# Eight of sixteen modulation additions in the chain over the chunks, instead of four

## The chip, the cores and the metric

The kernel runs on one core of one Trainium2 chip. The metric is the device time of one execution in microseconds; the time of a kernel is the median of its runs.

## The reference

Two residual layers of a streaming encoder run over 256 positions of width 2048. Layer 0 mixes over time with a delta-rule state (32 heads of 64), layer 1 with sparse attention; each is followed by a SwiGLU network. Every sub-layer is modulated by shift, scale and gate, which are projected from one vector `c`. The parts that bear on the change:

```python
mod_all = jnp.einsum('bd,lde->lbe', jax.nn.silu(c), ada_w) + ada_b[:, None, :]
# layer 0: shift1, scale1, gate1, shift2, scale2, gate2 = six pieces of 2048

def step(S, inp):                        # time mixing, one position
    r_t, w_t, k_t, v_t, kk_t, a_t = inp
    sa = jnp.einsum('bhij,bhj->bhi', S, -kk_t)
    S = (S * w_t[:, :, None, :]
         + sa[..., None] * (kk_t * a_t)[:, :, None, :]
         + v_t[..., None] * k_t[:, :, None, :])
    return S, jnp.einsum('bhij,bhj->bhi', S, r_t)
```

## The kernel before

Time mixing is done in eight iterations of four heads, in two tiles `j` of 128 partitions and in four chunks of 64 positions. An iteration has three stages: stage M forms the chunks' matrices, stage N inverts them by repeated squaring (`P2`, `P3`, `P4`, `W32`, `W64`), and stage C carries the state over the four chunks one after the other. Products are TensorE's, most copies out of PSUM are ScalarE's, and VectorE does masks, sums and the copy `Uu` in every chunk. Beside this each iteration computes 512 values of the modulation: sixteen rows of `ada_w` are loaded into a ring and added up by VectorE, one instruction per row (`adas`), each from a load of 256 KB that may start once the addition eight places earlier is done. VectorE executes its instructions in program order, so the place of an addition decides what stands behind it. `prep_a` to `prep_e` prepare the next iteration's inputs.

Of the kernel before, what the change touches and what calls it, by code (L numbers as in the profile page):

```python
# [1735 lines left out]
class Program:  # L1736
# [25 lines left out]
    def s(self, name):  # L1762

        if name not in self.sems:
            self.sems[name] = self.nc.alloc_semaphore(name)
        return self.sems[name]
# [348 lines left out]
    def rwkv(self, loras):  # L2115
# [14 lines left out]
        def bank(j, b, side=LEFT):  # L2130
            return ps[:, 4 * j + b, side]
# [34 lines left out]
        def ada_op(dve, i, n):  # L2166

            u = n // PER
            dve.wait_ge(s(f"row_loaded{n % 8}"), i * 32 + 16 * (n // 8 + 1))
            if n == 0:  # L2170
                wait(dve, "ada_summed", i + sums0)
            else:
                dve.wait_ge(s("ada_row"), i * KT + n)
            acc = self.ada_acc[:, 0:W]
            row = self.ada_ring[:, u % 2, (n % PER) * W:(n % PER + 1) * W]
            if n == 0:
                last = nc.vector.tensor_scalar(acc, row, self.sc[:, n:n + 1], None, MUL)
            else:
                last = nc.vector.scalar_tensor_tensor(acc, row, self.sc[:, n:n + 1], acc, MUL, ADD)  # L2179
            last.then_inc(s("ada_row"), 1)  # L2180
# [207 lines left out]
        def vector(dve):  # L2388
# [6 lines left out]
            def prep_a(i):  # L2395
                for j in range(2):
                    b = R[j]
                    dve.wait_ge(s(f"in_loaded{j}"), i * 32 + 32)
                    past(dve, i, "Pn")
                    nc.vector.tensor_tensor_scan(b["Ls"][:], self.carry[:], b["in"][:, 3, :], 0.0, MUL, ADD).then_inc(s("Ls"), 1)  # L2400

            def prep_b(i, j):
                b = R[j]
                r, k, v, sw, a = (b["in"][:, n, :] for n in range(5))
                at(dve, i, "Ls", j)
                tt("Lx", b["Px"][:], b["Ls"][:], sw, SUB)
                nc.vector.tensor_scalar(b["k2"][:], a, col(i, PV_KA, j), self.omka[:, bass.ds(i * 2 + j, 1)], MUL, ADD).then_inc(s("t1"), 1)
                at(dve, i, "t1", j)
                tt("k2", b["k2"][:], b["k2"][:], k, MUL)
                at(dve, i, "k2", j)  # L2410
                nc.vector.scalar_tensor_tensor(b["rb"][:], r, col(i, PV_RK, j), b["k2"][:], MUL, MUL).then_inc(s("rb"), 1)

            def prep_c(i, q):
                for j in range(2):
                    at(dve, i, "rbs", j)
                    nc.vector.tensor_scalar(R[j]["rk"][:], bank(j, 0), 1e-24, None, MAX).then_inc(s("ssc"), 1)
                    past2(dve, i, "yb")
                    tt("bon", R[j]["bon"][q][:], bank(j, 0, RIGHT), R[j]["in"][:, 2, :], MUL)

            def prep_d(i, q, j):  # L2420
                b = R[j]
                at(dve, i, "Px", j)
                past(dve, i, "M1p")
                tt("rho", b["rho_al"][q][:, :, 1], chunks(b["in"][:, 0, :]), chunks(b["Pi"][:]), MUL)
                past(dve, i, "D8Bp")
                tt("ka", b["ka"][:], b["k2"][:], b["Pn"][:], MUL)

            def prep_e(i, q, j):
                b = R[j]
                at(dve, i, "rkn", j)  # L2430
                tt("kkn", b["kk"][:], b["q1"][:], b["rk"][:], MUL)
                at(dve, i, "kkn", j)
                tt("kka", b["q1"][:], b["kk"][:], b["in"][:, 4, :], MUL)
                tt("al", b["rho_al"][q][:, :, 0], chunks(b["kk"][:]), chunks(b["Px"][:]), MUL)
                at(dve, i, "kka", j)
                tt("be", b["be"][:], b["q1"][:], b["Pn"][:], MUL)
# [15 lines left out]
            def rest_of_M3(i):  # L2452
                for j in range(2):
                    tt("A", R[j]["A"][:], heads4(bank(j, 3)).unsqueeze(1).to_broadcast([P, 2, NC, HD]),
                       self.m_A[:].unsqueeze(2).to_broadcast([P, 2, NC, HD]), MUL)

            def keys(i):
                for j in range(2):
                    at(dve, i, "M2p", j)
                    tt("BF", R[j]["BF"][:], pairs_of(j, 1), bc_pairs(self.m_BF), MUL)  # L2460

            def normed(i):
                for j in range(2):
                    b = R[j]
                    at(dve, i, "rsv", j)
                    tt("yn", b["y"][:], b["yc"][:], b["yr"][:], MUL)

            def gated_in(i, q):
                for j in range(2):
                    b = R[j]  # L2470
                    at(dve, i, "yn", j)
                    at(dve, i, "bon", j)
                    nc.vector.scalar_tensor_tensor(b["y"][:], b["y"][:], col(i, PV_LNW, j), b["bon"][q][:], MUL, ADD).then_inc(s("yb"), 1)

            def gated(i):
                for j in range(2):
                    b = R[j]
                    at(dve, i, "yb", j)
                    dve.wait_ge(s(f"g_loaded{j}"), i * 16 + 16)
                    nc.vector.scalar_tensor_tensor(b["yo"][:], b["y"][:], col(i, PV_LNB, j), b["g"][:], ADD, MUL).then_inc(s("yg"), 1)  # L2480
# [7 lines left out]
            def grow(i, name, b, op, prev):  # L2488
                for j in range(2):
                    at(dve, i, name + "p", j)  # L2490
                    at(dve, i, prev, j)
                    tt(name, R[j]["W"][:], R[j]["W"][:], heads4(bank(j, b)), op)

            def adas(i, *ns):
                for n in ns:
                    ada_op(dve, i, n)

            def stage_N(i, q, post, prep):
                rest_of_M3(i)
                if prep:  # L2500
                    prep_a(i + 1)
                adas(i, 4)
                keys(i)
                if prep:
                    for j in range(2):
                        prep_b(i + 1, j)
                adas(i, 5)
                grow(i, "P2", 1, ADD, "P1")
                adas(i, 6, 7)
                grow(i, "P3", 1, ADD, "P2")  # L2510
                adas(i, 8)
                grow(i, "P4", 3, ADD, "P3")
                if post:
                    normed(i - 1)
                    gated_in(i - 1, 1 - q)
                adas(i, 9, 10, 11, 12)
                grow(i, "W32", 1, SUB, "P4")
                if prep:
                    prep_c(i + 1, 1 - q)
                adas(i, 13, 14, 15)  # L2520
                grow(i, "W64", 3, SUB, "W32")

            def stage_C(i, q, post, prep):
                for c in range(NC):
                    for j in range(2):
                        dve.wait_ge(s("Up"), i * 8 + (2 * c + j + 1))
                        nc.vector.tensor_copy(R[j]["Uu"][:], bank(j, 3, slice(c * HD, (c + 1) * HD))).then_inc(s("U"), 1)
                    if c == 0:
                        if prep:
                            for j in range(2):  # L2530
                                prep_d(i + 1, 1 - q, j)
                        dve.wait_ge(s("ada_summed"), i + (sums0 + 1))
                        nc.vector.tensor_tensor(self.mod[:, bass.ds(i * MS + ADA_FIRST, MS)], bank(0, 3, slice(T, T + MS)),
                                                self.pv[:, bass.ds(i * MS + (PV_ADA + ADA_FIRST), MS)], ADD).then_inc(s("mod_ready"), 1)
                    if c in (1, 2) and prep:
                        prep_e(i + 1, 1 - q, c - 1)
                    if prep:
                        adas(i + 1, c)
                    if c == 2 and post:
                        gated(i - 1)  # L2540

# [5 lines left out]
                prep_d(0, 0, j)  # L2547
                prep_e(0, 0, j)
            stage_M(0, False)
            adas(0, 0, 1, 2, 3)  # L2550
            stage_N(0, 0, False, True)
            stage_C(0, 0, False, True)
            stage_M(1, False)
            for i in range(1, L - 2, 2):
# [18 lines left out]
        def tensor(pe):  # L2573
# [181 lines left out]
            for j in range(2):  # L2755
                var(L - 1, j)

        return Stage(sync, scalar, vector, tensor)

    def ffn(self, layer, pieces, following):  # L2760
# [114 lines left out]
```

## Time and profile before

| | |
|---|---|
| time, median of 3 runs | 2768.28 us (2766.37 to 2772.34) |
| profiled execution, its own time | 2766.65 us |
| its span | 2765.0 us |
| granted TensorE clock, mean | 0.988 |
| PE busy | 2648.5 us (96%) |
| DVE busy | 1975.5 us (71%) |
| ACT busy | 1285.8 us (47%) |
| additions of 512 values, L2179 | 120 of 747 ns, from 450.5 to 760.5 us |

The span is from the first to the last recorded instruction of one execution. PE is TensorE, DVE VectorE, ACT ScalarE. Most of the span is dense products, in which PE is nearly always busy; time mixing is the stretch from about 448 to 775 us, and there VectorE was busy for 261 of 327 us.

### The profile page before, as it was taken

How to read it: one execution, taken by the hardware profiler on the slowest of the kernel's cores; microseconds unless marked ns; L12 is line 12 of the kernel's file. 1: busy time of each engine (PE TensorE's matmuls, PEld its weight loads, DVE VectorE, ACT ScalarE, POOL GpSimd, SP SyncE). 2: the span in 40 equal slices, each digit the busy share in tenths (PEclk: the TensorE clock that was granted, in tenths of full speed). 3: DMA queues.
4: the chain of work that ended last, by engine and by line, in shares of the span. 5: the costliest groups of instructions: out<-in, count | busy, mean ns of one | idle time of the engine just before them, and what ended most of it. 6: DMA issues, size and time to landing. Idle time of an engine off the chain costs nothing.

```text
span 2765.0 us, 54578 instructions
## 1 busy us (share of the span) xinstructions
PE 2648.5 (96%) x20513; PEld 2275.3 (82%) x20513; DVE 1975.5 (71%) x2611; ACT 1285.8 (47%) x1968; POOL 45.1 (2%) x89
## 2 busy tenths in 40 slices
PE   7899998888889999999999999999999999999999
PEld 2488887888877888888888888887878888888887
DVE  5678845888878777777777776667887655555556
ACT  2355545445444444444444454445454444444444
POOL 1000002000000000000000000000000000000000
PEclk9999999999999999999999999999999999999999
DMA  9989958444466888888788768756878666666653
GB/s 326 322 274 307 303 151 294 140 150 133 121 202 213 288 274 289 284 278 283 271 283 282 235 200 287 221 195 204 279 244 285 218 191 188 189 190 190 185 169 125
DMA packets 486748, 640.15 MB, mean 232 GB/s; under 512 B 23701, under 2 KB 429626, under 8 KB 469946
## 3 DMA queue, kind: packets, MB, share of 16 engines
q1 hardware_dynamic: 482746, 625.32, 68.9%
q0 software_dynamic: 3840, 12.59, 1.2%
q8 instruction: 113, 1.85, 0.3%
q14 instruction: 49, 0.40, 0.0%
HBM read 623.14 MB, written 14.68 MB: 231 GB/s over the span
## 4 chain that ended last, share of the span: by engine, by line
PE 67%; DVE 3%; ACT 1%; issue 1%; DVEq 0%; ACTq 0%
PE ps L1958 42%; PE ps L1962 21%; PE ps L1559 1%; PE ps L1552 1%; DVE wlo L1942 1%; ACT whi L1937 0%; DVE ada_acc L2013 0%; DVE nt L132 0%; DVE act L145 0%; PE ps L1586 0%; PE ps L1714 0%; PE ps L1543 0%; PE ps L1594 0%; PE ps L2028 0%; PE ps L1576 0%
## 5 line engine op out<-in xcount | busy, mean ns | idle before, releaser
L1942 DVE TENSOR_TENSOR wlo<-raw,whi 128x1024 fp32r<-128x1024 f32 (+1 forms) x768 | 904.4, 1193 | 468.1 <-ACT whi L1937 466.1
L1958 PE MATMUL ps<-act,whi 128*128 128x512 f32 x3784 | 1192.4, 396 | 5.6 <-issue 4.4
L1937 ACT ACTIVATE whi<-raw 128x1024 fp32r<-128x1024 f32 (+1 forms) x768 | 779.2, 1031 | 668.4 <-PE ps L1962 664.6
L1962 PEld LDWEIGHTS ps<-act,wlo 128*128 128x128 f32 x3784 | 712.4, 188 | 168.6
L1962 PE MATMUL ps<-act,wlo 128*128 128x256 f32 x3784 | 744.7, 278 | 0.0
L1958 PE MATMUL ps<-hid,whi 128*128 128x512 f32 x2176 | 679.9, 393 | 9.1 <-DVE wlo L1942 8.1
L1958 PEld LDWEIGHTS ps<-act,whi 128*128 128x128 f32 x3784 | 577.2, 189 | 11.5 <-issue 10.2
L1962 PEld LDWEIGHTS ps<-hid,wlo 128*128 128x128 f32 x2176 | 409.7, 188 | 89.6
L1962 PE MATMUL ps<-hid,wlo 128*128 128x256 f32 x2176 | 432.7, 279 | 0.0
L1958 PEld LDWEIGHTS ps<-hid,whi 128*128 128x128 f32 x2176 | 331.8, 188 | 13.0 <-DVE wlo L1942 8.7
L2013 DVE SCALAR_TENSOR_TENSOR ada_acc<-ada_ring,sc,ada_acc 128x2048 f32<-128x2048 f32 x128 | 300.4, 2347 | 0.3
L94 ACT ACTIVATE small<-ps 128x512 f32<-128x512 f32 x172 | 99.9, 581 | 32.1 <-PE ps L1962 32.1
L2179 DVE SCALAR_TENSOR_TENSOR ada_acc<-ada_ring,sc,ada_acc 128x512 f32<-128x512 f32 x120 | 89.6, 747 | 5.8 <-DMA ada_ring<-in_ada_w 0.6
L380 ACT ACTIVATE hid<-hf 128x512 f32 (+1 forms) x44 | 27.8, 632 | 140.5 <-DVE hf L394 140.5
L377 ACT ACTIVATE sig<-sgt 128x512 f32<-128x512 f32 x44 | 27.8, 632 | 92.5 <-DVE sgt L99 92.5
L2246 ACT ACTIVATE DX<-ps 128x512 f32<-128x512 f32 x64 | 37.1, 591 | 56.5 <-PE ps L2581 56.4
L397 DVE TENSOR_TENSOR hid<-hf,hid 128x512 f32 (+1 forms) x44 | 30.5, 693 | 43.5 <-ACT hid L380 43.5
L315 ACT ACTIVATE tmp<-x 128x512 f32 (+1 forms) x28 | 17.7, 632 | 93.5 <-DVE x L323 93.5
L323 DVE SCALAR_TENSOR_TENSOR x<-gsum,mod,x 128x256 f32 (+1 forms) x120 | 52.9, 482 | 11.2 <-DVE gsum L99 10.4
L2581 PE MATMUL ps<-DX 64*64 64x64 f32 x1280 | 49.1, 223 | 4.9 <-issue 3.4
L2581 PEld LDWEIGHTS ps<-DX 64*64 64x64 f32 x1280 | 43.8, 138 | 8.7 <-issue 8.7
L1170 PE MATMUL ps<-first_ring,sc 128*1 128x512 f32 x80 | 35.9, 592 | 9.5 <-DMA first_ring<-in_ada_w 9.3
(290 smaller groups left out, 2213.8 us busy)
## 6 DMA issues: line engine op xcount, KB each, us to landing
raw<-in_f_w SPq DMA_DIRECT2D x480, 512.0 KB, 4.6
ada_ring<-in_ada_w SPq DMA_DIRECT2D x140, 1024.0 KB, 7.6
raw<-in_a_w_rkv SPq DMA_DIRECT2D x96, 512.0 KB, 5.4
ada_ring<-in_ada_w SPq DMA_DIRECT2D x128, 256.0 KB, 3.2
raw<-in_b_w_in SPq DMA_DIRECT2D x56, 512.0 KB, 4.3
raw<-in_f_w SPq DMA_DIRECT2D x64, 384.0 KB, 4.0
first_ring<-in_ada_w SPq DMA_DIRECT2D x20, 1024.0 KB, 10.9
raw<-in_a_w_o SPq DMA_DIRECT2D x32, 512.0 KB, 6.9
```

Source lines behind the costliest of these rows:

```text
L94: p.nc.scalar.activation(self.small[:, g], p.ps[:, 2 * g:2 * g + 2, T:2 * T], ACT.Copy).then_inc(p.s(f"small_out{g}"), 1)
L323: last = p.nc.vector.scalar_tensor_tensor(p.x[:, bass.ds(m, 1), :], p.gsum[:, g, b:b + 1, :], p.mod[:, bass.ds(m + 16 * self.gate, 1)], p. ...
L397: nc.vector.tensor_tensor(p.hid_lo[:, bass.ds(i * 2, 2), :], p.hf[:], p.hid_hi[:, bass.ds(i * 2, 2), :].bitcast(F32), SUB).then_inc(s("hid ...
L1170: last = nc.tensor.matmul(p.ps[0:1, self.rows_bank[q], :], p.sc[:, 4 * kk + r:4 * kk + r + 1], p.first_ring[slot][:, r * 512:(r + 1) * 512 ...
L1937: self.nc.scalar.activation(self.whi[:, u % SPL, 0:n], self.raw[:, u, 0:n], ACT.Copy).then_inc(self.s("hi_ready"), 1)
L1942: self.nc.vector.tensor_tensor(self.wlo[:, u % SPL, 0:n], self.raw[:, u, 0:n], self.whi[:, u % SPL, 0:n].bitcast(F32), SUB).then_inc(self. ...
L1958: self.nc.tensor.matmul(self.ps[0:c1 - c0, banks[b], :], hi[:, kk, c0:c1], src[:, k].rearrange("p a t -> p (a t)"), start=k == 0, stop=False)
L1962: last = self.nc.tensor.matmul(self.ps[0:c1 - c0, banks[b], T:2 * T], lo[:, kk, c0:c1], src[:, k, 0, :], start=False, stop=k == ktotal - 1)
L2013: self.nc.vector.scalar_tensor_tensor(self.ada_acc[:], self.ada_ring[:, j % 2, :], self.sc[:, bass.ds(r * 2 + (a % 16 + j), 1)], self.ada_ ...
L2179: last = nc.vector.scalar_tensor_tensor(acc, row, self.sc[:, n:n + 1], acc, MUL, ADD)
L2246: nc.scalar.activation(dst, src, ACT.Copy, scale=scale).then_inc(s(name), 1)
L2581: last = nc.tensor.matmul(o[h], lhsT[h], rhs[h], start=start, stop=stop, skip_group_check=True)
```

## The change

The additions 4 to 7 of the next iteration move from stage N into stage C, two after each chunk instead of one. The rest are spread anew over stage N; ahead of the first iteration's stage N stand eight instead of four.

```diff
                 rest_of_M3(i)
                 if prep:
                     prep_a(i + 1)
-                adas(i, 4)
                 keys(i)
                 if prep:
                     for j in range(2):
                         prep_b(i + 1, j)
-                adas(i, 5)
+                adas(i, 8)
                 grow(i, "P2", 1, ADD, "P1")
-                adas(i, 6, 7)
+                adas(i, 9)
                 grow(i, "P3", 1, ADD, "P2")
-                adas(i, 8)
+                adas(i, 10)
                 grow(i, "P4", 3, ADD, "P3")
                 if post:
                     normed(i - 1)
                     gated_in(i - 1, 1 - q)
-                adas(i, 9, 10, 11, 12)
+                adas(i, 11, 12, 13)
                 grow(i, "W32", 1, SUB, "P4")
                 if prep:
                     prep_c(i + 1, 1 - q)
-                adas(i, 13, 14, 15)
+                adas(i, 14, 15)
                 grow(i, "W64", 3, SUB, "W32")
...
                     if prep:
-                        adas(i + 1, c)
+                        adas(i + 1, 2 * c, 2 * c + 1)
                     if c == 2 and post:
                         gated(i - 1)
...
             stage_M(0, False)
-            adas(0, 0, 1, 2, 3)
+            adas(0, *range(8))
             stage_N(0, 0, False, True)
```

## Rows read from the trace of the kernel before

**Rows 1.** Timeline, VectorE, one solve: start, us, instruction xcount [idle before <-releaser].
```profile
580.05 0.69 DVE L2400 TENSOR_TENSOR_SCAN Ls<-carry,in 128x256 f32<-128x256 f32 x1 [1.11 <-DMA in<-scr]
...
589.29 0.89 DVE L2390 TENSOR_TENSOR W<-W,ps 128x256 f32<-128x256 f32 x2 [0.39 <-PE ps L2581]
...
596.21 0.74 DVE L2390 TENSOR_TENSOR W<-W,ps 128x256 f32<-128x256 f32 x2
```

**Rows 2.** Timeline, VectorE, the chain over the chunks that follows, and the next XE.
```profile
605.10 0.23 DVE L2527 COPY Uu<-ps 128x64 f32<-128x64 f32 x1 [0.84 <-PE ps L2581]
...
608.47 0.58 DVE L2527 COPY Uu<-ps 128x64 f32<-128x64 f32 x2 [0.38 <-PE ps L2581]
...
611.87 0.35 DVE L2527 COPY Uu<-ps 128x64 f32<-128x64 f32 x2
...
613.82 0.69 DVE L2390 TENSOR_TENSOR XE<-ps,m_XE 128x512 f32<-128x512 f32 x1 [0.94 <-PE ps L2581]
```

**Rows 3.** Timeline, TensorE, the same solve: W32's product for both tiles.
```profile
595.20 1.15 PE L2581 MATMUL ps<-DX 64*64 64x64 f32 x32
```

## The prediction

> The change acts inside time mixing, eight iterations of about 41 us, where VectorE is nearly always busy: about 34 us of each. TensorE's small products and ScalarE's copies alternate with it in one chain. An addition costs 0.75 us. Its work is only moved, so what counts is which idle time on VectorE it fills and which it opens.
>
> In the solve, four additions leave, 3.0 us. The one ahead of the keys should be a full gain, 0.75 us. The one between P2 and P3 gains nothing: VectorE waited 0.39 us for P3's product already, so that wait grows instead [rows 1]. The one ahead of W32 gains perhaps 0.3 us: W32 begins without idle time, but TensorE's product for it began only at 595.20, so its first half was ready just before [rows 1, 3]. The one ahead of W64 gains perhaps 0.55 us, for the same reason. Together about 1.6 us an iteration.
>
> In the chain over the chunks, four enter. Chunk 0 has 0.84 us of idle time ahead of the next copy, which swallows one. Chunk 1 has 0.38 us, so 0.37 is lost. After chunk 2 the copy starts without idle time, so 0.75 is lost. After chunk 3, XE waited 0.94 us for TensorE, which swallows the last [rows 2]. I take 1.3 us lost, with something for chunk 0.
>
> So 0.3 us is gained an iteration, some 2 us in all. The scan's wait for its loaded tile, 1.11 us where it stands, also absorbs part of chunk 2's loss in about three iterations, another 2 us [rows 1]. The last iteration's chain takes no additions, which gives about 1 us; the first iteration takes its eight ahead of its keys, which gives about half back. The sum is about 4.5 us: 2764 us.
>
> The strongest way to end slower: the copies in the chain gate TensorE and ScalarE, so that each of four chunks loses its full 0.75 us while the solve stays bound by its products; with 1.5 us lost in seven iterations, that is 2779 us.
>
> I predict 2764 us, range 2754 to 2772; chances 0.38 faster, 0.41 within 0.2%, 0.21 slower.

## The result and the profile after

The change makes the kernel slower by a quarter of a per cent, and the 95% interval lies wholly above 1; about 4 us less were forecast, and the time lies above the forecast's range.

| | before | after |
|---|---|---|
| time, median of 18 runs each | 2767.67 us | 2774.39 us (2771.72 to 2780.49) |
| ratio to before | | 1.0025, 95% interval 1.0019 to 1.0031 |
| profiled execution, its own time | 2766.65 us | 2771.9 us |
| its span | 2765.0 us | 2770.2 us |

The two traces place the difference. The first row in each fence is VectorE's first XE of the second iteration, the second is the first instruction behind time mixing (the timeline of VectorE: start in us, duration, engine, line, operation, tiles, count, idle time before and what ended it). Before:

```profile
494.30 0.69 DVE L2390 TENSOR_TENSOR XE<-ps,m_XE 128x512 f32<-128x512 f32 x1 [3.27 <-PE ps L2581]
...
778.52 0.48 DVE L303 MEMSET sqacc<- 128x512 f32 x1 [0.47 <-PEq L2087]
```

After:

```profile
499.62 0.69 DVE L2390 TENSOR_TENSOR XE<-ps,m_XE 128x512 f32<-128x512 f32 x1 [3.04 <-PE ps L2580]
...
783.20 0.48 DVE L303 MEMSET sqacc<- 128x512 f32 x1 [0.47 <-PEq L2087]
```

Time mixing began at the same place (XE of the first iteration at 446.93 and 446.96 us) and ended 4.7 us later, of 5.2 us in the span. By this pair of traces the whole of it, 5.3 us, arises in the first iteration, and the seven others together come out even or a little shorter. The experiments show that a single pair of traces is too coarse for that.

The rows that answer to those of before, from the same iteration. The first fence answers to [rows 1]: the scan's wait for its tile, then P3 and W32.

```profile
584.82 0.69 DVE L2400 TENSOR_TENSOR_SCAN Ls<-carry,in 128x256 f32<-128x256 f32 x1 [1.10 <-DMA in<-scr]
...
594.60 0.89 DVE L2390 TENSOR_TENSOR W<-W,ps 128x256 f32<-128x256 f32 x2 [1.25 <-PE ps L2580]
...
601.24 0.89 DVE L2390 TENSOR_TENSOR W<-W,ps 128x256 f32<-128x256 f32 x2 [0.49 <-PE ps L2580]
```

P3's wait grew from 0.39 to 1.25 us, so the addition taken away ahead of it gained nothing; W32 now waits 0.49 us; the scan waits as long as before. The second fence answers to [rows 2], the copies of the chain and the next XE:

```profile
609.50 0.35 DVE L2526 COPY Uu<-ps 128x64 f32<-128x64 f32 x2
...
612.75 0.35 DVE L2526 COPY Uu<-ps 128x64 f32<-128x64 f32 x2
...
616.78 0.35 DVE L2526 COPY Uu<-ps 128x64 f32<-128x64 f32 x2
...
618.73 0.69 DVE L2390 TENSOR_TENSOR XE<-ps,m_XE 128x512 f32<-128x512 f32 x1
```

None of these copies has idle time ahead of it any more, nor has XE: VectorE bounds this chain from the second copy on. [Rows 3], W32's product, still takes 1.15 us (it began at 600.50 us).

The granted clock and TensorE's own rows show something else in the first iteration. Here is TensorE's timeline of after at the start of the first solve (stage N of the first iteration):

```profile
457.13 1.12 PE L2580 MATMUL ps<-centre,vb 64*64 64x64 f32 x16 [4.28 <-DVE A L2390]
458.00 1.09 PE L2580 MATMUL ps<-ident,ka 64*64 64x64 f32 x16
...
460.56 2.89 PE L2580 MATMUL ps<-DX 64*64 64x64 f32 x54
463.70 0.50 PE L2580 MATMUL ps<-DX 64*64 64x64 f32 x9 [0.25 <-issue]
```

The same stretch of before:

```profile
453.68 0.68 PE L2581 MATMUL ps<-centre,vb 64*64 64x64 f32 x16 [1.36 <-DVE A L2390]
454.16 0.66 PE L2581 MATMUL ps<-ident,ka 64*64 64x64 f32 x16
...
455.56 1.79 PE L2581 MATMUL ps<-DX 64*64 64x64 f32 x54
459.10 0.50 PE L2581 MATMUL ps<-DX 64*64 64x64 f32 x9 [1.75 <-issue]
```

Four more additions stand ahead of the masks A, so TensorE waits 4.28 us for A instead of 1.36, and the products that follow take 1.09 us a group instead of 0.66. The 54 products of DX end 6.1 us later (at 463.45 instead of 457.35 us): 3.45 of it is the later start, 2.65 the slower products. What follows them is only 4.6 us later, since TensorE stood still there before too, for 1.75 us with nothing in the profile that released it ("issue"), and in after for 0.25.

### The profile page after: what moved, and what is told of

It reads as the page before. It is cut to its first block, busy times and chain, and to the rows that moved or that the text cites. A ratio compares the mean times of both kernels' runs of the same rounds, so it can differ in the third digit from the quotient of the medians.

```text
span 2770.2 us, 54578 instructions
## 1 busy us (share of the span) xinstructions
PE 2654.5 (96%) x20513; PEld 2279.2 (82%) x20513; DVE 1976.0 (71%) x2611; ACT 1285.9 (46%) x1968; POOL 45.1 (2%) x89
## 4 chain that ended last, share of the span: by engine, by line
PE 68%; DVE 2%; ACT 1%; issue 1%; DVEq 0%; ACTq 0%
PE ps L1958 43%; PE ps L1962 21%; PE ps L1559 1%; PE ps L1552 1%; DVE wlo L1942 1%; DVE ada_acc L2013 0%; ACT whi L1937 0%; PE ps L1980 0%; DVE nt L132 0%; PE ps L1586 0%; PE ps L1714 0%; PE ps L1543 0%; PE ps L1594 0%; PE ps L2028 0%; PE ps L1576 0%
## 5 line engine op out<-in xcount | busy, mean ns | idle before, releaser
L2390 DVE TENSOR_TENSOR W<-W,ps 128x256 f32<-128x256 f32 x80 | 33.2, 420 | 32.6 <-PE ps L2580 31.2
```

Source lines behind the costliest of these rows:

```text
L2390: nc.vector.tensor_tensor(out, a, b, op).then_inc(s(name), 1)
```

## The experiments

Theory A: the loss comes from the first iteration, where eight additions stand ahead of A. Rival B: it comes from the second addition in each chunk, which delays the copies of the chain in every iteration. The first three kernels ran on one chip beside the kernel before (median 2766.40 us of 27 runs), the last two on one beside 2764.99 us of 21 runs; each has 11 runs. A difference given in us is worked out from the ratio; the medians themselves differ from it by up to 1.2 us.

**The first iteration alone changed.** Later iterations keep one addition a chunk and the old spread.

```diff
 # on the kernel before; first = the first iteration
-                adas(i, 4), adas(i, 5), adas(i, 6, 7), adas(i, 8), ...
+                first: nothing, (8), (9), (10), (11, 12, 13), (14, 15); others as before
-            adas(0, 0, 1, 2, 3)
+            adas(0, *range(8))
```

> Only the first iteration is changed: its eight additions 0 to 7 stand ahead of its stage N, the rest of that stage as in the change; every later iteration keeps one addition a chunk. Theory A (the loss comes from the first iteration, where the additions stand ahead of the masks that TensorE waits for): slower than the kernel before by about 5 us, 2772 to 2774 us, and XE of iteration 1 near 499.6 instead of 494.3 us in the trace. Rival B (the loss comes from two additions a chunk, which delay the copies of the chain in every iteration): within 1 us of the kernel before, 2768 us.

Measured: 2770.66 us, ratio 1.0013 (1.0004 to 1.0022), 3.6 us slower. From XE of the first to XE of the second iteration its trace has 52.53 us, after 52.66, before 47.37. So the first iteration does cost, but about half of the whole and less than A's 5 us in time, and rival B's "within 1 us" falls too.

**All but the first iteration changed.**

```diff
 # on the kernel before; first iteration: (4), (5), (6, 7), (8), (9..12), (13, 14, 15) as before
+                others: nothing, (8), (9), (10), (11, 12, 13), (14, 15)
-                        adas(i + 1, c)
+                        adas(i + 1, 2 * c, 2 * c + 1)
```

> The first iteration's stage N and the additions ahead of it stand as before; two additions a chunk everywhere and the new spread in the stage N of the later iterations. Theory A: the kernel before, 2766 to 2769 us, since iterations 1 to 6 summed to 242.2 us before and 242.1 us after. Rival B: as the whole change, 2773 to 2775 us.

Measured: 2771.14 us, ratio 1.0014 (1.0005 to 1.0023), 3.9 us slower. Theory A as the whole cause falls, and so does B. The two halves add up, 1.0013 and 1.0014 against 1.0025: there are two causes of like size.

What the second addition does to an undisturbed chain, that is, to the shortest one of a trace, in the timeline of VectorE. Before, one addition a chunk, from the first copy of an iteration to the next XE, 725.63 to 736.53, 10.90 us:

```profile
725.63 0.56 DVE L2527 COPY Uu<-ps 128x64 f32<-128x64 f32 x2 [0.18 <-PE ps L2581]
...
728.90 0.58 DVE L2527 COPY Uu<-ps 128x64 f32<-128x64 f32 x2 [0.51 <-PE ps L2581]
...
730.86 0.74 DVE L2179 SCALAR_TENSOR_TENSOR ada_acc<-ada_ring,sc,ada_acc 128x512 f32<-128x512 f32 x1
731.52 0.38 DVE L2527 COPY Uu<-ps 128x64 f32<-128x64 f32 x2
...
734.73 0.35 DVE L2527 COPY Uu<-ps 128x64 f32<-128x64 f32 x2
...
736.53 0.69 DVE L2390 TENSOR_TENSOR XE<-ps,m_XE 128x512 f32<-128x512 f32 x1 [0.79 <-PE ps L2581]
```

After, two a chunk, 687.91 to 700.67, 12.76 us:

```profile
687.91 0.23 DVE L2526 COPY Uu<-ps 128x64 f32<-128x64 f32 x1
...
691.60 0.35 DVE L2526 COPY Uu<-ps 128x64 f32<-128x64 f32 x2
...
693.33 1.60 DVE L2179 SCALAR_TENSOR_TENSOR ada_acc<-ada_ring,sc,ada_acc 128x512 f32<-128x512 f32 x2
694.84 0.35 DVE L2526 COPY Uu<-ps 128x64 f32<-128x64 f32 x2
...
698.88 0.35 DVE L2526 COPY Uu<-ps 128x64 f32<-128x64 f32 x2
...
700.67 0.69 DVE L2390 TENSOR_TENSOR XE<-ps,m_XE 128x512 f32<-128x512 f32 x1
```

Copy to copy, the chunks grow from 3.27, 2.62 and 3.21 to 3.69, 3.24 and 4.04 us; the last copy to XE stays at 1.8. The idle 0.51 us ahead of the second copy is gone and did not suffice; ahead of the third and fourth copies there was none. The other chains hold more waits for TensorE and grow less: in iterations 2 to 7 of the three traces with one addition a chunk there the chain takes 12.4 us in the mean (10.89 to 15.04), of the three with two 13.3 us (12.76 to 14.67).

**The whole change, with the masks ahead of the additions in the first iteration.**

```diff
                 rest_of_M3(i)
+                first: adas(0, 0, 1, 2, 3); keys(0); adas(0, 4, 5, 6, 7)
                 if prep:
                     prep_a(i + 1)
-                keys(i)
+                others: keys(i)
...
-            adas(0, *range(8))
```

> The whole change, but in the first iteration VectorE writes the masks A ahead of the eight additions and BF between the fourth and the fifth, and the scans behind them; the amount of VectorE work ahead of P2 is the same. Theory A1 (TensorE starves for A and then runs at 1.2 GHz): its wait of 4.3 us ahead of the product with vb and its half clock there go, P3 of the first iteration comes about 2 us sooner, and the time is about 2 us under the change, 2772 us. Rival A2 (the sum of VectorE's work ahead of P2 sets it, in whatever order): within 0.7 us of the change, 2774 us.

Measured: 2772.05 us, ratio 1.0016 (1.0007 to 1.0025); after stands at 1.0025 (1.0019 to 1.0031), and the intervals overlap. The median is the one that A1 named, but the trace does not bear A1 out by itself. P4 was summed from 466.79 us on, in after from 472.97: TensorE no longer waited for A, and a stall of 3.35 us ahead of P3's second half, for which the profile shows no releaser, was gone too. Then the gain was given back, in VectorE's timeline:

```profile
466.79 0.81 DVE L2390 TENSOR_TENSOR W<-W,ps 128x256 f32<-128x256 f32 x2
467.52 0.74 DVE L2179 SCALAR_TENSOR_TENSOR ada_acc<-ada_ring,sc,ada_acc 128x512 f32<-128x512 f32 x1
475.85 0.75 DVE L2179 SCALAR_TENSOR_TENSOR ada_acc<-ada_ring,sc,ada_acc 128x512 f32<-128x512 f32 x1 [7.58 <-DMA ada_ring<-in_ada_w]
```

The addition 12 waited 7.58 us for its load, and W32 stands behind it. About half of the wait is VectorE being there sooner: in the kernel before, the same addition, behind its load too, began at 472.20 us. The other half, 3.6 us, is a later load. It is issued behind eight loads of 512 KB for the following linear, and those behind loads that wait for the additions 0 to 3, which this kernel does 1.6 us later; the first of the eight was issued at 457.20 us, in after at 455.00. So this kernel does not settle the question between A1 and A2; it turned one wait into another.

**The first iteration alone changed, with A where it stood before.** It leaves the additions 0 to 3, and with them those loads, in their place.

```diff
 # on the kernel in which the first iteration alone is changed
                 rest_of_M3(i)
+                first: adas(0, 4, 5, 6, 7)
                 if prep:
                     prep_a(i + 1)
...
-            adas(0, *range(8))
+            adas(0, 0, 1, 2, 3)
```

> As the kernel in which only the first iteration is changed (1.0013 of the kernel before), but there VectorE writes the masks A behind the first four additions, where they stood before, and the other four additions behind A and ahead of the scans and of BF. Theory A1 (what costs is that TensorE waits for A and then runs at 1.2 GHz): TensorE's wait for A falls from 3.7 to about 1.4 us, and at least half of the loss goes, to 1.0005 of the kernel before or less. Theory A2 (BF and P2, which still come behind all eight additions, set it): the loss stays, 1.0012 or more.

Measured: 2767.99 us, ratio 1.0007 (0.9998 to 1.0016). The ratio is between the two bounds given, and its interval overlaps with that of the kernel it is built on (1.0013); the trace is plainer. From XE to XE the first iteration takes 47.54 us, against 52.53 with A behind all eight and 47.37 before. TensorE's rows are as before again:

```profile
453.42 0.68 PE L2584 MATMUL ps<-centre,vb 64*64 64x64 f32 x16 [1.36 <-DVE A L2390]
453.90 0.66 PE L2584 MATMUL ps<-ident,ka 64*64 64x64 f32 x16
```

The table by stretches (us; busy time of PE, PEld, DVE, ACT, POOL; then the granted clock, the DMA share and GB/s) shows TensorE's clock in the stretch that followed. This kernel:

```profile
458.00:462.00 4.00, 3.23 (x106) 3.22 (x106) 3.90 (x10) 1.19 (x2) 0.00 (x0) 1.00 1.05 356
```

After, with A behind all eight:

```profile
458.00:462.00 4.00, 4.00 (x81) 4.00 (x80) 3.93 (x10) 1.73 (x4) 0.00 (x0) 0.50 1.07 361
```

BF and P2, which still stand behind all eight additions here, do not hold the iteration up in this trace. But P2 did come late: its sum began at 463.31 us instead of 461.00, and TensorE waited 1.74 us for it. This kernel, then the kernel before:

```profile
463.87 0.76 PE L2584 MATMUL ps<-W,DX 64*64 64x64 f32 x19 [1.74 <-DVE W L2390]
466.18 0.62 PE L2584 MATMUL ps<-W,DX 64*64 64x64 f32 x13 [1.55 <-issue]
```

```profile
462.25 0.74 PE L2581 MATMUL ps<-W,DX 64*64 64x64 f32 x18
466.33 0.62 PE L2581 MATMUL ps<-W,DX 64*64 64x64 f32 x13 [3.35 <-issue]
```

The stall without a releaser is 1.8 us shorter here and ends at about the same time, so it hid P2's lateness. A2 falls for the traced execution; what a late P2 would cost without that stall is not shown. The timed ratios, 1.0007 and 1.0013 with intervals of 0.0009 either way, do not separate the two kernels.

**All but the first iteration changed, with the second addition of each chunk cut to 8 of 512 columns.**

```diff
 # on the kernel in which all but the first iteration is changed
+                if n in (1, 3, 5, 7) and not first:
+                    acc, row = acc[:, 0:8], row[:, 0:8]
```

> As the kernel in which the first iteration stands as before and all else is changed (1.0014 of the kernel before), but the additions 1, 3, 5 and 7 of iterations 1 to 7 cover 8 of their 512 columns, so that most of their work is left out: each chunk then holds one addition and a very small one. Theory (the second addition in a chunk costs the chain 1.87 us an iteration, while the solve gains 1.2): the chain from the first copy to XE falls from 12.76 back towards 11 us, the solve keeps 21.3 us from A to the first copy, and the time is 7 to 10 us under the kernel before, 0.9965 to 0.9975. Rival (the loss of the changed iterations comes from later loads or other stalls, and not from the second addition in a chunk): the chain falls, but waits elsewhere take it back, and the time is within 2 us of the kernel before, 0.9993 or more.

Measured: 2763.29 us, ratio 0.9996 (0.9987 to 1.0005): 5.0 us under the kernel with full additions (1.0014), but not 7 to 10 under the kernel before. The direction is the theory's, the size not. The small addition isn't free: where a pair of full ones took 1.60 us, a full and a small one take 1.07, and the undisturbed chain fell from 12.76 to 11.68 us, not to 10.90:

```profile
687.05 1.07 DVE L2181 SCALAR_TENSOR_TENSOR ada_acc<-ada_ring,sc,ada_acc 128x512 f32<-128x512 f32 x2
688.05 0.35 DVE L2530 COPY Uu<-ps 128x64 f32<-128x64 f32 x2
```

So taking most of the second addition's work away removes the loss (1.0005 to 1.0023 with it, 0.9987 to 1.0005 without). This kernel leaves work out rather than moving it, so its time alone does not say where VectorE gained; the shorter chain does in part.

## Why the prediction was wrong

The measured outcome, 6.9 us slower (ratio 1.0025), has two causes of like size: in the first iteration the additions hold up TensorE, and in the later ones the chain over the chunks loses more by its second additions than the solve gains. With only the first iteration changed the kernel was 3.6 us slower (1.0013, 1.0004 to 1.0022); with all but the first changed it was 3.9 us slower (1.0014, 1.0005 to 1.0023).

- **The first iteration.** The forecast gave it half a microsecond of loss: it "takes its eight ahead of its keys". That step failed. What stands directly behind the eight is not the keys but the masks A, and TensorE waits for A at that moment. It waited 4.28 us instead of 1.36, then ran at 1.2 GHz where it had run at 2.4 (granted clock 0.50 instead of 1.00 in the 4 us from 458 us), so a group of sixteen products took 1.09 us instead of 0.66. The Trainium skill (TensorE: Matmul & The Clock Gate, "What's actually happening") says that the clock is gated by how busy the engine has lately been; the trace agrees, with 4.28 us of idle time ahead of the half clock. By the end of these products TensorE was 6.1 us late, 3.45 by the wait and 2.65 by the clock; a stall that the kernel before has there too took up 1.5 of it. The first iteration grew from 47.37 to 52.66 us, 3.8 us ahead of the first copy `Uu` of its chain and 1.5 in the chain. With only that iteration changed it took 52.53 us, and with A put back there ahead of the additions 4 to 7 47.54 us, at a clock of 1.00 in the same 4 us. In that last trace a second stall, 1.8 us shorter than before, hid that the sum P2 came 2.3 us late; and its time, 1.0007 (0.9998 to 1.0016), is too near the 1.0013 for the times alone to tell. The wait for A is shown as the cause by the traces, not by the times.

- **The chain over the chunks (stage C).** The forecast lost 1.3 us an iteration, "with something for chunk 0"; an undisturbed chain lost 1.86 (10.90 to 12.76 us). Two steps failed. The idle time was read off one iteration, 0.84 us ahead of the second copy, where most iterations show 0.51. And an addition was priced at its 0.75 us, while a second one directly behind the first costs 0.85 (two take 1.60), as it waits for the first one's sum. So the first chunk lost 0.42 us instead of about 0.2, the second 0.62 instead of 0.37 and the third 0.83 instead of 0.75; the fourth lost nothing, as forecast.

- **The solve (stage N).** The forecast gained 1.6 us an iteration; the shortest solves with a following iteration, from A to the first copy, went from 22.53 to 21.31 us, a gain of 1.2. By places: 0.64 us ahead of the keys (0.75 forecast: an addition between independent operations occupies VectorE for about 0.65), 0.3 ahead of W32 as forecast, and 0.71 ahead of W64 (0.55). Between P2 and P3 the wait for the product grew and nothing was gained, as forecast; and where P3 had come soon after P2, 2.2 us, as in these solves, it now comes after 2.6, a loss that the forecast left out. Mechanism right, sum 0.4 us too high.

- **The sum.** The forecast gained 0.3 us in each later iteration, and they lost 3.9 us together: the loss is larger than the gain, and the forecast had the sign of this small difference wrong. With the sizes above, seven chains at 1.86, six solves at -1.22 and the last solve at -1.11 (22.46 to 21.35; about 1 was forecast) make 4.6 us. That this is near 3.9 is in part luck, since most stages are longer than the shortest. In the mean over iterations 2 to 7 of three traces with the change there and three without, the chain lost 0.9 us and the solve gained 0.7, while single stages of one kind scatter by 1 us and more. So the sign is shown by the time, and how the loss divides over all iterations stays open. Cutting the second addition of each chunk to 8 of 512 columns took those iterations from 1.0014 to 0.9996 and their shortest chain from 12.76 to 11.68 us: the loss goes with that addition's work.

- **The scan's wait for its tile.** It was to absorb 2 us. It did not: in the traces of before and after, the scans of the second to seventh iterations waited 2.75 and 3.48 us in all. Why the tiles do not come relatively sooner was not tried.

- **The way named for the other side**, copies that lose their full price in each chunk while the solve stays bound by its products, up to 2779 us, is what happened in part: an undisturbed chain lost about half of the price of its four additions (1.86 of 3.4 us), and the solve kept a gain. The first iteration was in neither.

One trace of each kernel could not have told this. Iterations 2 to 7 took 242.2 us before and 242.1 after, which looks like no change; but two other kernels with the same instructions as before in these iterations took 240.7 and 245.5. TensorE stalls for up to 3.35 us with nothing in the profile that released it, at places that differ a little from one execution to another. The timed ratios told the two causes apart; the shortest of the repeated stages give their sizes where no such stall interferes.

## What to carry to other kernels

When work is moved, list what stands behind its new place on that engine, and in the first and last turn of the loop too: a filler that is harmless in the loop can stand ahead of the one operation another engine waits for. Read the idle time that is to swallow it from several iterations and take the common one, and price an operation that depends on the one before it by their joint duration. In this kernel a chain without slack was a poor place for fillers.

## What the runs showed of the hardware

- Two additions into the same accumulator, each waiting for the one before it, start 0.85 us apart (1.60 us for two of 0.75), while an independent operation starts 0.66 us after one (730.86 to 731.52, in the kernel before). The Trainium skill (VectorE: DVE Perf Modes, "The DRAIN you can't avoid") has eight copies equally long with a semaphore after each or only after the last; that is not a case of dependent operations, and here the dependent step cost 0.19 us more.
- An addition of 8 columns took 0.23 us where one of 512 took 0.75, and behind a full one the two took 1.07: cutting a dependent operation to almost nothing left 0.3 us of it.
- A wait can move from one engine to a load: with the masks ahead of the additions VectorE came to its addition 12 sooner, and its load, queued behind 4 MB of others, landed 3.6 us later than before. The wait was 7.58 us, with the DMA engines busy throughout (share 1.02 to 1.10 from 462 to 476 us).
- TensorE stood still in the first solve with no releaser in the profile, for 3.35 us both before and after, on the same instruction, while the DMA engines were busy throughout (share 1.09 to 1.10). With A put back ahead of the additions 4 to 7 the stall there was 1.55 us, and it ended where that of before did. What it waits for was not tried. The row of after, from TensorE's timeline:

```profile
470.93 1.00 PE L2580 MATMUL ps<-W,DX 64*64 64x64 f32 x13 [3.35 <-issue]
```
